# Weight loads of a bidirectional encoder layer: sixteen memory lanes, and loads of four chunks instead of two

## The edit

All weights are laid out in HBM by lanes: the first index is one of 16 groups of eight partitions, then comes the load, then the partition in the group, so that what one group needs of one load after the other lies in one run of memory. Chunks 0 to 13 are loaded as pairs as before, from that layout. Chunks 14 to 245 are loaded as 58 quads: one DMA with 32 KB for each partition (and 256 bytes of padding in HBM) into four neighbouring slots, issued when the chunk that held the last of the four has been used; TensorE waits for the whole quad at its first chunk. The ring still has 12 slots. The last four chunks are loaded as before.

```diff
 SINGLES = 4
 PAD = 64
+LANES = 16
...
-PAIRED = CHUNKS - SINGLES
+PAIRED = 14
+QUADS = (CHUNKS - SINGLES - PAIRED) // 4
+QUADED = PAIRED + 4 * QUADS
...
+        quad_landed = [sem(f"quad_landed{i}") for i in range(RAW // 4)]
...
             def load_pair(c):
                 slot = slot_of("w", c)
                 slot_free(LOADS.index(("w", c + 1)))
-                sp.dma_start(raw[:, slot:slot + 2].rearrange("p s n -> p (s n)"), weight_pairs[c // 2][:, 0:2 * SUBS * N]).then_inc(
+                sp.dma_start(raw[:, slot:slot + 2].rearrange("p s n -> p (s n)"), weight_pairs[:, c // 2, :, 0:2 * SUBS * N]).then_inc(
                     raw_landed[slot // 2], 16)
+
+            def load_quad(c):
+                slot = slot_of("w", c)
+                slot_free(LOADS.index(("w", c + 3)))
+                sp.dma_start(raw[:, slot:slot + 4].rearrange("p s n -> p (s n)"),
+                             weight_quads[:, (c - PAIRED) // 4, :, 0:4 * SUBS * N]).then_inc(quad_landed[slot // 4], 16)
...
             for c in range(EARLY, PAIRED, 2):
                 load_pair(c)
-            for c in range(PAIRED, CHUNKS):
+            for c in range(PAIRED, QUADED, 4):
+                load_quad(c)
+            for c in range(QUADED, CHUNKS):
                 load_single(c)
...
                     if n < PAIRED:
                         place = LOADS.index(("w", n - n % 2))
                         pe.wait_ge(raw_landed[place % RAW // 2], 16 * (place // RAW + (place % RAW > 0)))
+                    elif n < QUADED:
+                        pe.wait_ge(quad_landed[slot_of("w", n) // 4], 16 * ((n - PAIRED) // RAW + 1))
                     else:
-                        pe.wait_ge(single_landed[n - PAIRED], 16)
+                        pe.wait_ge(single_landed[n - QUADED], 16)
...
-        "weight_pairs": np.pad(weights[:PAIRED].reshape(-1, 2, P, SUBS * N).transpose(0, 2, 1, 3).reshape(-1, P, 2 * SUBS * N),
-                               ((0, 0), (0, 0), (0, PAD))),
-        "weight_singles": lay(weights[PAIRED:]),
+        "weight_pairs": np.pad(weights[:PAIRED].reshape(-1, 2, LANES, P // LANES, SUBS * N).transpose(2, 0, 3, 1, 4).reshape(LANES, -1, P // LANES, 2 * SUBS * N),
+                               ((0, 0), (0, 0), (0, 0), (0, PAD))),
+        "weight_quads": np.pad(weights[PAIRED:QUADED].reshape(-1, 4, LANES, P // LANES, SUBS * N).transpose(2, 0, 3, 1, 4).reshape(LANES, -1, P // LANES, 4 * SUBS * N),
+                               ((0, 0), (0, 0), (0, 0), (0, PAD))),
+        "weight_singles": lay(weights[QUADED:]),
```

More of the change, by code:

```diff
@@ L128 @@
 EARLY = 8
-PAIRED = CHUNKS - SINGLES
+PAIRED = 14
+QUADS = (CHUNKS - SINGLES - PAIRED) // 4
+QUADED = PAIRED + 4 * QUADS
+assert QUADED == CHUNKS - SINGLES
 FOLDS = KT.bit_length() - 1
@@ L176, in bias_rows, with build @@
                   OWN_COLS - 1 - col[:, None] + key_col[None, :]].transpose(1, 0, 2)
-def build(nc, x_win, x_rest, p_own, gain_cols, gain_rows, gains_qk, rpb_rows, weight_pairs, weight_singles, rope_q, rope_k,
+def build(nc, x_win, x_rest, p_own, gain_cols, gain_rows, gains_qk, rpb_rows, weight_pairs, weight_quads, weight_singles, rope_q, rope_k,
           col_mask, ident, y):
@@ L395, in load_single @@
                 slot_free(LOADS.index(("w", c)))
-                source = weight_singles[c - PAIRED]
+                source = weight_singles[c - QUADED]
                 if c < CHUNKS - 1:
-                    sp.dma_start(raw[:, slot], source).then_inc(single_landed[c - PAIRED], 16)
+                    sp.dma_start(raw[:, slot], source).then_inc(single_landed[c - QUADED], 16)
                 else:
```

## The computation

```python
def encoder_layer(h, p_l, ...):
    proj = rmsnorm(h, g_pre_mix) @ w_in                 # 2048 x 8704
    ...
    ya = neighbourhood_attention(qa, ka, va, rpb) @ w_branch_a
    yb = gqa_attention(qb, kb, vb) @ w_branch_b
    mix = (jax.nn.sigmoid(gate_a) * ya + jax.nn.sigmoid(gate_b) * yb) @ w_out
    h = h + rmsnorm(mix, g_post_mix)
    g, u = jnp.split(rmsnorm(h, g_pre_ffn) @ w_ffn_in, 2, axis=-1)
    h = h + rmsnorm((jax.nn.silu(g) * u) @ w_ffn_out, g_post_ffn)
    h = h + rmsnorm(jax.nn.sigmoid(h @ w_ple_gate) * (p_l @ w_ple), g_ple)
    return h
```

## The kernel as it stood

| | |
|---|---|
| time, median of 3 runs | 807.69 us (807.59 to 811.47) |
| the profiled execution's own time | 808.78 us |
| its span, slowest core (others from 801.5) | 807.0 us |
| TensorE matmul busy | 595.2 us (74%) |
| VectorE, ScalarE, GpSimd busy | 115.3, 91.5, 26.0 us |
| moved by DMA | 266.05 MB, mean 330 GB/s |
| chain that ended last | DMA 71%, TensorE 20%, issue 7% |

### Profiler output for the unedited kernel

One profiled execution on the slowest core, in us unless ns is written; L12 is line 12 of the kernel. 1 busy time (PEld: TensorE's weight loads), 2 busy tenths in 40 slices (PEclk: granted clock), 3 DMA queues, 4 the chain that ended last, 5 costly groups with the idle time before them and its releaser, 6 DMA issues.

```text
span 807.0 us, 5503 instructions; the slowest of 8 cores (801.5 to 807.0 us)
## 1 busy us (share of the span) xinstructions
PE 595.2 (74%) x2366; PEld 201.3 (25%) x2366; DVE 115.3 (14%) x180; ACT 91.5 (11%) x175; POOL 26.0 (3%) x27
## 2 busy tenths in 40 slices
PE   0998999996775769678666777677667686666775
PEld 0433444431121212222111222222112122211223
DVE  3045100300002211310100101101010000000314
ACT  3001101121021101210100001100010000000312
POOL 5321000000000000000000000000000000000000
PEclk9999999999999877898999988999899999998988
DMA  8999999999999999999999999999999999999991
GB/s 259 308 335 337 341 336 338 341 336 339 338 334 341 340 344 338 342 335 344 339 343 343 346 333 339 342 342 341 338 343 340 342 342 344 339 344 339 340 328 55
DMA packets 19888, 266.05 MB, mean 330 GB/s; under 512 B 2380, under 2 KB 2892, under 8 KB 3480
## 3 DMA queue, kind: packets, MB, share of 16 engines
q1 hardware_dynamic: 19784, 265.44, 97.2%
q10 hardware_dynamic: 80, 0.26, 0.1%
HBM read 265.17 MB, written 0.52 MB: 329 GB/s over the span
## 4 chain that ended last, share of the span: by engine, by line
DMA 71%; PE 20%; issue 7%; ACT 0%; DVE 0%; SPq 0%; DVEq 0%; POOLq 0%; POOL 0%
DMA raw<-weight_pairs 71%; PE bank L904 12%; PE bank L899 7%; PE bank L937 0%; PE bank L982 0%; DVE out_t L858 0%; DVEq L181 0%; ACT shift L471 0%; ACT ka_t L506 0%; SPq L385 0%; PE bank L927 0%; DVE ffn L615 0%; POOLq L181 0%; POOL n_rstd L453 0%; SPq L404 0%
## 5 line engine op out<-in xcount | busy, mean ns | idle before, releaser
L904 PE MATMUL bank<-raw,h_s 128*64 128x512 f32 (+1 forms) x928 | 216.7, 618 | 89.4 <-DMA raw<-weight_pairs 89.4
L904 PEld LDWEIGHTS bank<-raw,h_s 128*64 128x64 f32 x928 | 66.5, 151 | 231.3 <-DMA raw<-weight_pairs 123.8
L904 PE MATMUL bank<-raw,hid_s 128*64 128x512 f32 x352 | 90.6, 664 | 39.0 <-DMA raw<-weight_pairs 39.0
L904 PE MATMUL bank<-raw,own_s 128*64 128x512 f32 x384 | 91.2, 626 | 20.6 <-DMA raw<-weight_pairs 20.6
L471 ACT COPY shift<-bank 64x512 f32<-64x512 f32 (+1 forms) x61 | 34.1, 560 | 541.8 <-PE bank L904 541.1
L899 PE MATMUL bank<-raw,win_s 128*128 128x512 f32 x160 | 76.3, 619 | 22.4 <-DMA raw<-weight_pairs 22.4
L904 PEld LDWEIGHTS bank<-raw,hid_s 128*64 128x64 f32 x352 | 25.8, 151 | 102.8 <-DMA raw<-weight_pairs 55.9
L904 PEld LDWEIGHTS bank<-raw,own_s 128*64 128x64 f32 x384 | 27.2, 142 | 82.0 <-issue 51.8
L899 PEld LDWEIGHTS bank<-raw,win_s 128*128 128x128 f32 x160 | 30.8, 197 | 60.5 <-issue 55.7
L904 PE MATMUL bank<-raw,att_s 128*64 128x512 f32 x128 | 32.3, 644 | 13.5 <-DMA raw<-weight_pairs 13.5
L904 PE MATMUL bank<-raw,mix_s 128*64 128x512 f32 x128 | 34.2, 690 | 8.1 <-DMA raw<-weight_pairs 7.5
(11 more groups left out here) (144 smaller groups left out, 235.6 us busy)
## 6 DMA issues: line engine op xcount, KB each, us to landing
raw<-weight_pairs SPq DMA_DIRECT2D x123, 2048.0 KB, 32.8
raw<-weight_singles SPq DMA_DIRECT2D x3, 1024.0 KB, 32.3
raw<-x_win SPq DMA_DIRECT2D x1, 1024.0 KB, 7.8
raw<-x_rest SPq DMA_DIRECT2D x1, 1024.0 KB, 10.4
raw<-weight_singles SPq DMA_DIRECT2D x2, 512.0 KB, 31.1
rope_kt<-rope_k SPq DMA_DIRECT2D x1, 256.0 KB
bias<-rpb_rows SPq DMA_DIRECT2D x1, 256.0 KB
y<-out_t SPq DMA_DIRECT2D x1, 256.0 KB, 2.9
```

What stands on the lines that cost most here:

```text
L904: ins = nc.tensor.matmul(bank[half, acc_bank(a), 0:width], stationary[NAMES[u]][:, k], moving, start=k < 2, stop=ends)
```

## Measured

New time over old: 1.555, so slower.

The changed kernel takes 1258.38 us (median of 4 runs, 1255.04 to 1258.76), the kernel before 808.30 us in the same runs: a ratio of 1.555, 95% interval 1.550 to 1.560. It is slower by more than half, far outside the range of the forecast.

A forecast was written before the change was run, and what follows sets the result against it. The prediction took the DMA transfers, busy all the time at 341 GB/s, to set the pace; minus 7 us for larger rows and plus 4 us for a longer end gave minus 3 us, about 804.5 us, range 796 to 813 us.

The forecast's parts named there:

- The step that failed: Weight loads laid out by lanes: the forecast said it couldn't price their effect on the rate; no term in the sum.
- strongest other side: Weight stream: memory, not rows, sets the rate; only the longer end and a lower clock remain, about 813 us; slower 0.25.
- The rate of the larger rows (minus 7 us): Quad loads of 232 chunks: half as many rows give 1.6% or 11 us; half to two thirds put in, minus 7 us.
- The longer end (plus 4 us): End of stream: last two pairs start together, putting one more pair's work, 3.65 to 5.35 us, onto the path: plus 4 us.
- No idle DMA engines: Load queue: a quad issued after its last slot is free leaves at least one whole quad queued, so no idle engines.

## Looking back

### Why the prediction was wrong

**The main cause.** The weight loads lost rate, from 341 to 214 GB/s in the middle of the stream, because their source is led by an index of 16 instead of by the 128 partitions. With that shape alone on the old kernel, its layout all but unmoved, the time was 1211.92 us against 808.7. With each partition's rows in a run of memory of its own, 2.05 MB apart, and the old shape it was 805.39 us. With the quads kept and the lanes taken out it was 811.40 us, against 1258.38 us with them. The stream is 265.43 MB; at 213 GB/s that is 1246 us, and at 340 GB/s 781 us, so the loss of rate (465 us) covers the measured 450 us.

**How the shape does it.** In the runs the rate goes with the partitions that are written at the same time. Loads of 64 neighbouring partitions, with the old addresses, ran at 217 to 221 GB/s in the slowest core; loads of 16 neighbouring partitions at 125 to 135 GB/s early in the run in the slowest core; loads led by 128 partitions ran at 332 to 341 GB/s, with two or three indices. In the changed kernel a 16 KB row took 1219 ns on average, and 99 of 100 took over 900 ns, where an undisturbed row before took 608: nearly all rows at half speed, as when two writers share one door. The Trainium skill, page DMA: Bandwidth & Descriptors, section The descriptor swizzle, says that a load to 128 partitions is dealt out so that each engine gets two groups of four partitions, 32 apart, and writes through one port of its own. The Trainium skill, page SBUF — State Buffer, section on the DMA port swizzle, says that partitions 32 apart share a port and that partitions 0 to 63 reach 8 of 16 ports, asymptote about 218 GB/s. The 217 to 221 GB/s of the loads of 64 partitions agree with that figure, but only in the cores that stayed slow: the fastest core climbed to 384 GB/s with the same loads, while the landings of one pair and the next came to overlap by 13.4 us. An estimate from the port map of the same page of the Trainium skill gives half the rate for the changed kernel too, if each of the 16 lanes goes to one engine, which then writes eight neighbouring partitions: engines four apart would start on the same port and move on together. This last step, which engine wrote which partitions, is read from the pages of the Trainium skill and from the factor of two; no record here names the engines.

A rival is left. In the runs with the old layout the rows that lie together in memory also go to neighbouring partitions, so these runs by themselves don't tell a limit where memory is read from one where SBUF is written. Against the reading side speaks that the lanes lie 15.3 MB apart for the quads of the changed kernel and 0.13 MB apart in the run with the shape alone, and both start at the same 214 to 218 GB/s. No run wrote other partitions from the same rows read at the same time.

**The step that failed.** The forecast said of the lanes that their effect on the rate couldn't be priced, and then summed as if it were zero; it was 447 us, the difference between the changed kernel and the one with quads alone. Its range of 796 to 813 us and its strongest other side (memory sets the rate, 813 us) also held only what the quads do. The lanes act on the resource that set the pace: the DMA engines were busy at a share of 1.00 before, so a loss of rate goes into the time in full. An effect that can't be priced there belongs into the range and into the chances.

**The rate of the larger rows (minus 7 us): wrong.** Rows of 32 KB were forecast to gain 7 us, from windows of 3 us near the end, at 317 to 318 GB/s, that were read as the price of 8 KB rows: some 25 ns for each row. Rows of 8 KB all through the kernel ran at 336 to 337 GB/s, so the step from 8 to 16 KB is worth about 1%; a row of 8 KB took 389 ns on average and one of 16 KB 770 ns, which leaves some 8 ns for each row, an estimate from these two means. The step from 16 to 32 KB is worth nothing here: quads without lanes had a mean of 1546 ns for a row, against 770 ns for half of it, and ran at 332 and 336 GB/s in windows that showed 341 before. What made the windows at the end low isn't settled; in one of the two the share was 0.96, in the other 1.02.

**The longer end (plus 4 us): right.** One more pair's work was forecast to go onto the path, since the last two pairs would land together. The work after the last large load grew from 12.34 to 15.77 us with quads alone and to 16.34 us in the changed kernel. Quads alone took 811.40 us against 808.70, a ratio of 1.0024 with an interval of 1.0002 to 1.0045: about this term, with no gain against it.

**No idle DMA engines: right.** That a whole quad would always be queued behind the one in flight held: the share stays at 1.01 in the changed kernel, and at 1.00 with quads alone. That is also why the loss can't be seen in the busy share: at 214 GB/s it read 1.01, at 341 GB/s 1.00, and only the bytes per second and the length of single rows tell.

**What the slow stream did to TensorE.** Its waits for weights rose from 195.0 to 565.8 us, its mean granted clock fell from 0.919 to 0.751, and its matmuls' busy time rose from 595.2 to 671.0 us. This stayed off the path but for the end, since the DMA share stayed near 1.01 and TensorE waited for 57 of the 58 quads. (The page's chain passes through its matmuls for 24%, as a load is issued only when its last slot has been used; the share tells that other loads were moving meanwhile.)

### What to carry to other kernels

Keep the 128 partitions as the first index of a load's source, all of them in one load, and let a new layout in memory come behind it: rows 2 MB apart cost nothing, while a leading index of 16, or loads of 64 partitions in turn, made the kernel take half as long again. Where a stream already keeps all DMA engines busy, a change to how a load is described must be priced as a change of its rate, and read back from GB/s and from the time of one row, not from the busy share. Larger rows only pay while a row's own cost is seen in the rate: from 16 to 32 KB it wasn't.

### What the runs showed of the hardware that was not expected

- The rate of the loads went with the set of partitions of one load: 341 GB/s with 128 led by one index, and in the slowest core 217 to 221 with 64 and 125 to 135 early in the run with 16.
- This loss can shrink along the run: with 16 partitions at a time the rate rose from 125 to about 200 GB/s within the slowest core, and the cores, with equal work, ended between 1215.9 and 1653.4 us. With 64 at a time it rose from 213 to 384 GB/s in the fastest core, above the 341 of the kernel before, and stayed at 216 to 223 in the slowest from the third slice on. In the changed kernel, with its 32 KB rows, it stayed between 205 and 221 GB/s in the slowest core until the last slice.
- 128 streams, each through a run of its own with starts 2.05 MB apart, were read at the same 340 to 341 GB/s as one block.
